# Leaving out TensorE's extra products around the transposes of the norms

## What was changed

Four lines leave the helper that transposes the norms: the calls of `keep_warm` there. The calls elsewhere stay (in the attentions, at the first norm, ahead of the loop of the second block, and two single ones in the loop).

```diff
                     after_mixer = stage in ("n1", "n3", "n6")
                     j = 2 * q + m if after_mixer else 2 * m + q
-                    if after_mixer and (m, q) == (0, 0):
-                        keep_warm(14, 4)
-                    if not after_mixer and (m, q) == (1, 0) and stage != "n0":
-                        keep_warm(8, 0)
                     pe.wait_ge(y_ready, 4 * n + j + 1)
                     if m == 0:
                         bank_used(B, B.plan.tb[stage] + q)
```

## The computation

```python
def rmsnorm(x, g):
    xf = x.astype(jnp.float32)
    y = xf * lax.rsqrt(jnp.mean(xf * xf, axis=-1, keepdims=True) + NORM_EPS)
    return (y * g.astype(jnp.float32)).astype(x.dtype)

# first block, layer by layer
x = x + mixer(rmsnorm(x, g_mix))            # cut
x = x + swiglu(rmsnorm(x, ffn_norm[layer]), ffn_w_in[layer], ffn_w_out[layer])
...
# second block, layer by layer
x = x + FFN_RES_WEIGHT * swiglu_ffn(rms_norm(x, ffn1_norm[l]), ffn1_w1[l], ffn1_w2[l])
h = rms_norm(x, mix_norm[l])
...                                          # three mixers on h, gated into mix
x = x + mix @ w_o[l]
x = x + FFN_RES_WEIGHT * swiglu_ffn(rms_norm(x, ffn2_norm[l]), ffn2_w1[l], ffn2_w2[l])
```

## Where the time went without the edit

| what | before |
|---|---|
| median of 3 runs | 2068.22 us (2063.88 to 2071.86) |
| profiled execution | 2066.48 us |
| its span | 2064.8 us |
| TensorE matmul busy | 1994.7 us, 97% of the span, 12792 instructions |
| VectorE busy | 1379.3 us, 67% |
| ScalarE busy | 839.0 us, 41% |
| granted clock of TensorE, mean of the span | 0.984 |
| the extra products of `keep_warm` | 158, each two instructions of 275 ns (median) |

### One profiled run, no edit

How to read it: one execution, slowest core, us unless ns; L and a number is a source line. 1 busy time by engine, 2 the same in 40 slices (tenths; PEclk the granted TensorE clock), 3 DMA queues, 4 the chain that set the end, 5 groups by cost and what they waited for, 6 DMA issues and landing times.

```text
span 2064.8 us, 33629 instructions
## 1 busy us (share of the span) xinstructions
PE 1994.7 (97%) x12792; PEld 1798.1 (87%) x12792; DVE 1379.3 (67%) x1758; ACT 839.0 (41%) x1043; POOL 105.1 (5%) x130
## 2 busy tenths in 40 slices
PE   7989999999999999999999999999999999999998
PEld 7978888878888888899899988878888998998886
DVE  5477777756777767665566777777676447677776
ACT  4454433544333433433254343343334325444333
POOL 0003000500000000000200100000000002010000
PEclk9999999999999999999799999999999989999999
DMA  7503555404555555545233455565554433344553
GB/s 287 190 28 136 203 183 183 174 21 178 194 192 183 221 191 195 183 153 179 88 123 123 164 184 193 183 232 194 186 195 168 155 110 115 123 164 174 183 183 142
DMA packets 47761, 343.60 MB, mean 166 GB/s; under 512 B 5360, under 2 KB 5392, under 8 KB 7456
## 3 DMA queue, kind: packets, MB, share of 16 engines
q1 hardware_dynamic: 44784, 324.55, 43.6%
q0 software_dynamic: 2864, 17.46, 2.3%
HBM read 340.94 MB, written 1.05 MB: 166 GB/s over the span
## 4 chain that ended last, share of the span: by engine, by line
issue 65%; PE 28%; POOL 3%; DVE 3%; ACT 1%; DMA 0%; POOLq 0%; DVEq 0%; ACTq 0%
PE bank L816 8%; PE bank L700 4%; PE bank L702 4%; PE bank L701 4%; PE bank L815 3%; PE bank L759 1%; PE bank L867 1%; PE bank L891 1%; POOL rstd L592 1%; DVE y L1431 1%; POOL mix L690 1%; PE bank L818 0%; POOL gn L640 0%; POOL grs L592 0%; POOL rnorm L682 0%
## 5 line engine op out<-in xcount | busy, mean ns | idle before, releaser
L1394 DVE TENSOR_TENSOR wlo<-raw,whi 128x2048 fp32r<-128x2048 f32 x306 | 701.1, 2293 | 300.0 <-ACT whi L1102 298.8
L816 PE MATMUL bank<-ysp,whi 128*128 128x512 f32 x2112 | 731.8, 397 | 6.3 <-DVE ysp L1409 4.1
L1102 ACT ACTIVATE whi<-raw 128x2048 fp32r<-128x2048 f32 x307 | 586.1, 1909 | 286.8 <-PE bank L702 279.6
L815 PE MATMUL bank<-ysp,wlo 128*128 128x256 f32 x1848 | 516.0, 279 | 0.0
L816 PEld LDWEIGHTS bank<-ysp,whi 128*128 128x128 f32 x2112 | 382.2, 188 | 81.5 <-issue 6.0
L815 PEld LDWEIGHTS bank<-ysp,wlo 128*128 128x128 f32 x1848 | 349.0, 189 | 11.8
L1167 ACT ACTIVATE sg<-sg 128x256 f32<-128x256 f32 x132 | 55.2, 418 | 505.2 <-DVE sg L1488 505.2
L700 PE MATMUL bank<-ysp,wlo 128*128 128x256 f32 x704 | 203.5, 289 | 3.6 <-ACT ysp L1121 1.8
L700 PE MATMUL bank<-whi,ysp 128*128 128x256 f32 (+2 forms) x704 | 201.0, 286 | 5.0 <-DVE ysp L1409 1.7
L700 PE MATMUL bank<-whi,hl 128*128 128x512 f32 x528 | 205.7, 390 | 0.0
L702 PE MATMUL bank<-whi,hh 128*128 128x512 f32 x528 | 205.4, 389 | 0.0
(11 more groups left out here) (290 smaller groups left out, 2465.9 us busy)
## 6 DMA issues: line engine op xcount, KB each, us to landing
raw<-stream SPq DMA_DIRECT2D x307, 1024.0 KB, 4.8
gbc<-gains POOLq DMA_DIRECT2D x11, 512.0 KB, 3.9
cw<-small POOLq DMA_DIRECT2D x2, 2048.0 KB, 10.8
dbias<-dilb POOLq DMA_DIRECT2D x1, 2304.0 KB, 10.1
lng<-rows POOLq DMA_DIRECT2D x2, 1024.0 KB, 5.2
tab<-second POOLq DMA_DIRECT2D x1, 1724.0 KB, 9.3
x<-xin SPq DMA_DIRECT2D x2, 512.0 KB, 6.4
out<-y SPq DMA_DIRECT2D x1, 1024.0 KB, 3.8
```

Of the source, the lines that this page charges most:

```text
L815: pe.matmul(o[:, 0, :], lo[:, k, cols], yh[:, k, :], start=False, stop=False, skip_group_check=True)
L816: last = pe.matmul(o, hi[:, k, cols], ysp[:, :, k, :], start=k == 0, stop=k == 7)
L1102: act.activation(whi[s], raw[s], ACT.Copy).then_inc(hi_made, 1)
L1394: dve.tensor_tensor(wlo[s], raw[s], whi[s].bitcast(F32), ALU.subtract).then_inc(lo_made, 1)
```

## Measured

Run time stayed within half a per cent, up by 0.27%.

The kernel without the products takes 2073.32 us (median of 20 runs, 2067.35 to 2082.79); before it took 2068.84 us (20 runs, 2057.43 to 2076.41). The ratio is 1.0027 with a 95% interval of 1.0014 to 1.0039: slower by 0.27%, some 3 to 8 us. In the profiled execution the span went from 2064.8 to 2072.1 us, TensorE's busy time from 1994.7 to 1987.4 us, and its mean granted clock from 0.984 to 0.973.

A forecast was written before the change was run, and what follows sets the result against it. The prediction took TensorE, busy for 97% of the span, to bound the kernel. Clock losses of 5 and 3 us less 1 us won made some 7 us more (0.3%): 2075 us, 8 in 10 between 2065 and 2085.

The forecast's parts named there:

- What TensorE loses at a norm reaches the end: Whole kernel: TensorE is busy for 97% of the span, so its losses at a norm lengthen the kernel.
- The fourteen products after a mixer delay nothing, and 3.7 us of idle time lets the clock fall nearly always, 1 to 1.5 us each, 5 us over four: Four norms after a mixer: leaving the products out wins nothing; the clock falls from 1.00 to 0.50, costing 5 us.
- A fall at about half of the other five, 3 us together: Five other norms: gaps are shorter and broken by four transposes, so the clock falls at about half, costing 3 us.
- 0.1 to 0.3 us won at each of the five, about 1 us: Five other norms: transposes no longer begin behind the eight products but when y's first write is there; about 1 us won.
- some 7 us more: Whole kernel: 5 us and 3 us lost to the clock, less 1 us won by earlier transposes; 0.3% slower.
- clearly slower outcome: All nine norms: clock falls and stays down into the dense products, some 2 us each, 2086 us; over 0.5% slower: 0.26.

## Looking back

### Why the prediction was right

The cause of the slowdown is TensorE's clock: at eight of the nine norms it is down to 1.2 GHz when the transposes or the dense products behind them run, where before it was so at one. The norms lost 6.95 us in the trace of the changed kernel. With only the fourteen products left out that stand at the norms after a mixer, the kernel took 2072.74 us and these four norms lost 2.1 us; with only the eight left out that stand at the other norms, it took 2069.06 us and those five lost 3.6 us (the kernel before: 2069.97 us beside them). Norms whose products stayed lost nothing, but for one where the clock was low before too. Counted over the traces of these two, of the kernel before and of the one with all left out, the clock was down at 2 of 18 norms with the products in place and at 16 of 18 without. With all products back, but 8 columns wide instead of 128, the kernel took 2074.25 us and the norms lost 5.17 us, so it is not TensorE's standing still as such. Over all runs the mean granted clock went from 0.982 to 0.973.

- "What TensorE loses at a norm reaches the end": right. 6.95 us lost at the norms, 7.29 us between the two profiled executions; the differences elsewhere (3.8, 1.6 and -5.1 us) come with falls of the clock in stretches that the change does not touch, and nearly cancel in this pair of traces.
- "The fourteen products after a mixer delay nothing, and 3.7 us of idle time lets the clock fall nearly always, 1 to 1.5 us each, 5 us over four": it fell at all four, and they lost 1.34, 0.27, 1.19 and 1.06 us, 3.9 in sum. The estimate saw the size but not where it lies: at n6, the norm after the second block's mixers, the time from the first transpose to the first dense product grew by only 0.2 us (3.45 to 3.66), since slower transposes fill the wait for the copies that follows them, and the other 1 us was lost in the dense products, which began 2.25 us before the clock was back. The loss is small where the clock returns early (n3, after the second mixer: 0.27 us with 3.4 us at 0.50). The prediction read some four microseconds at 1.2 GHz off one earlier fall, which lasted 3.4 us; at the norms it was 3.4 to 10.2 us.
- "A fall at about half of the other five, 3 us together": more often than that: it was low at four of the five, where before it had been low at one. Their net change is 3.1 us.
- "0.1 to 0.3 us won at each of the five, about 1 us": this term was mis-sized; it is zero where it could be seen, at the one norm where the clock held. There the transposes did start 0.29 us earlier, but the next dense product came 3.50 us after the writes of y began, against 3.51. VectorE makes the low parts behind its own two writes of y, at the same time as before, and these probably set it, though the profile names ScalarE's high parts. The estimate priced the start of an instruction, not the last of the waits behind it.
- The sum of "some 7 us more" against 6.95 us at the norms is thus nearer than its parts were, and in that part luck: 5 against 3.9 for the norms after a mixer, and 3 less 1 against 3.1 for the others, so the errors cancel. By medians it is 4.5 us, by the ratio 3 to 8 us. The clearly slower outcome (some 2 us at each of nine norms, 2086 us) did not come: no norm lost more than 1.48 us.

The Trainium skill's page "TensorE: Matmul & The Clock Gate" says in Part 1 that the clock gate has two states, of 1.2 and 2.4 GHz, set by how busy the engine was lately. The traces agree on the levels: granted clocks of 0.50 and 1.00 on either side of each change. What the profile counts as busy did not tell whether the clock would hold, though: with 8-column products the engine was busy in all 2.40 us ahead of a fall.

What stays open: other widths and counts. Nothing between 8 and 128 columns, and no smaller count, was tried. The losses by norm come from one profiled execution of each kernel, and the same norm lost 0.37 us in one and 1.34 us in another. The time of the kernel with only the eight left out (ratio 1.0003, interval 0.9985 to 1.0021) neither shows nor excludes the 3.6 us that its trace has at the norms.

### What to carry to other kernels

Price a filler product by the granted clock in the dense work behind it, not by its own busy time or by the wait it fills: here 96 products that nobody reads are worth 0.27% of the time, as they run while TensorE would wait anyway. To see an effect of 0.3% among falls of the clock that come and go, line the traces up instruction by instruction and read the stretches that were changed; one pair of medians can hide it. And an earlier start counts only if the last wait behind it moves too.

### What was not expected of the hardware

TensorE's clock fell while the engine was occupied: products of 8 columns had kept it busy for 2.40 of 2.40 us when the granted clock went to 0.50. It also fell without a long unbroken gap: gaps of 1.09 and 2.36 us with four transposes (0.66 us) between them were followed by transposes at 0.50 of the clock, while gaps of 1.27 and 1.37 us with four transposes between them, behind a block of kept products that was busy for 5.52 us, were followed by transposes at 1.00. At that norm the clock fell all the same with 8-column products in the second gap, so which of these decides stays open.
